# Moving the per-head norm and rotation of the query tiles in a two-layer hybrid decoder trunk

**Profile.** How to read it: one execution, slowest core, us unless ns; L and a number is a source line. 1 busy time by engine, 2 the same in 40 slices (tenths; PEclk the granted TensorE clock), 3 DMA queues, 4 the chain that set the end, 5 groups by cost and what they waited for, 6 DMA issues and landing times.

```text
span 2154.1 us, 25290 instructions
## 1 busy us (share of the span) xinstructions
PE 2001.4 (93%) x9560; PEld 1658.2 (77%) x9560; DVE 1562.7 (73%) x1931; ACT 1290.9 (60%) x1624; POOL 1.3 (0%) x10
## 2 busy tenths in 40 slices
PE   6998899979997998899949999999999999999998
PEld 6777777768877787777748878788787878878787
DVE  6557855554447467855558889898898988889897
ACT  4565464344435555464327777677776777777775
POOL 0000000000000000000000000000000000000000
PEclk9999998999998999998959999999999999999999
DMA  6344322435444344322369989899898989989892
GB/s 219 106 153 139 116 98 91 172 128 181 173 143 157 124 134 144 118 100 96 117 235 336 365 311 370 319 367 348 324 369 316 375 321 350 358 322 379 308 373 82
DMA packets 219992, 497.30 MB, mean 231 GB/s; under 512 B 8622, under 2 KB 14988, under 8 KB 219660
## 3 DMA queue, kind: packets, MB, share of 16 engines
q1 hardware_dynamic: 219916, 496.29, 63.9%
HBM read 495.22 MB, written 1.05 MB: 230 GB/s over the span
## 4 chain that ended last, share of the span: by engine, by line
PE 82%; DVE 11%; ACT 4%; issue 3%; PEldq 0%; DMA 0%; POOLq 0%; DVEq 0%; SPq 0%; POOL 0%; ACTq 0%
PE ps L812 12%; PE ps L814 11%; PE ps L813 11%; PE ps L869 6%; PE ps L870 6%; PE ps L871 6%; PE ps L803 4%; PE ps L805 4%; PE ps L804 4%; DVE w_lo L1483 3%; PE ps L1123 2%; DVE w_lo L1542 1%; PE ps L1133 1%; PE ps L783 1%; PE ps L912 1%
## 5 line engine op out<-in xcount | busy, mean ns | idle before, releaser
L1483 DVE TENSOR_TENSOR w_lo<-piece,w_hi 128x1024 fp32r<-128x1024 f32 (+1 forms) x742 | 854.8, 1212 | 119.4 <-ACT w_hi L1167 119.4
L1167 ACT ACTIVATE w_hi<-piece 128x1024 fp32r<-128x1024 f32 (+1 forms) x742 | 731.3, 1048 | 87.7 <-PE ps L805 37.9
L812 PE MATMUL ps<-w_hi,xg_hi 128*128 128x512 f32 x896 | 356.6, 398 | 19.8 <-POOLq L727 14.2
L814 PE MATMUL ps<-w_hi,xg_lo 128*128 128x512 f32 x896 | 351.6, 392 | 0.0
L813 PE MATMUL ps<-w_lo,xg_hi 128*128 128x512 f32 x896 | 351.4, 392 | 0.0
L1542 DVE TENSOR_TENSOR w_lo<-piece,mixer_hi 128x1024 fp32r<-128x1024 f32 (+1 forms) x192 | 229.4, 1214 | 165.5 <-ACT mixer_hi L1213 164.7
L1213 ACT ACTIVATE mixer_hi<-piece 128x1024 fp32r<-128x1024 f32 (+1 forms) x192 | 198.1, 1049 | 188.9 <-PE ps L871 159.5
L812 PEld LDWEIGHTS ps<-w_hi,xg_hi 128*128 128x128 f32 x896 | 169.8, 190 | 56.4 <-issue 22.7
L803 PE MATMUL ps<-w_hi,hid_hi 128*128 128x512 f32 x536 | 209.5, 391 | 1.5 <-DVE hid_lo L1517 1.5
L805 PE MATMUL ps<-w_hi,hid_lo 128*128 128x512 f32 x536 | 208.7, 389 | 0.0
L804 PE MATMUL ps<-w_lo,hid_hi 128*128 128x512 f32 x536 | 208.5, 389 | 0.0
(11 more groups left out here) (272 smaller groups left out, 2729.1 us busy)
## 6 DMA issues: line engine op xcount, KB each, us to landing
piece<-in_moe_w_gate SPq DMA_DIRECT2D x56, 2048.0 KB, 8.2
piece<-in_moe_w_up SPq DMA_DIRECT2D x56, 2048.0 KB, 7.9
piece<-in_moe_w_down SPq DMA_DIRECT2D x56, 2048.0 KB, 7.9
piece<-in_w_in SPq DMA_DIRECT2D x30, 2048.0 KB, 9.1
piece<-in_ffn_w_gate SPq DMA_DIRECT2D x5, 2048.0 KB, 7.6
piece<-in_ffn_w_up SPq DMA_DIRECT2D x5, 2048.0 KB, 7.6
piece<-in_ffn_w_down SPq DMA_DIRECT2D x5, 2048.0 KB, 7.9
piece<-in_w_br_ssd SPq DMA_DIRECT2D x4, 2048.0 KB, 7.6
```

The costliest lines, as they stand in the source:

```text
L812: pe.matmul(b, a_hi, hi[:, cs_], start=(kk == 0), stop=False)
L814: last = pe.matmul(b, a_lo, hi[:, cs_], start=False, stop=(kk == KD - 1))
L1167: act.activation(hi, slots[s][:, at_:at_ + n], ACT.Copy).then_inc(S["hi_made"], 1)
L1483: dve.tensor_tensor(w_lo[s][:, at_:at_ + n], slots[s][:, at_:at_ + n], hi.bitcast(F32), ALU.subtract).then_inc(S["lo_made"], 1)
```

**Timings so far.**

- device time, median of 3: 2151.67 us (2151.42 to 2151.72)
- the profiled execution: span: 2154.1 us
- TensorE busy: 2001.4 us, 93%
- VectorE busy: 1562.7 us, 73%
- ScalarE busy: 1290.9 us, 60%
- TensorE in the chain that ended last: 82%
- VectorE in that chain: 11%

**Task.**

```python
def mla_branch(lat, q_norm_g, w_uq, kv_norm_g, w_ukv, q_head_g, k_head_g):
    q_lat, kv_lat, k_pe = jnp.split(lat, [256, 384], axis=-1)
    q = (rms_norm(q_lat, q_norm_g) @ w_uq).reshape(bsz, s, 16, 96)
    kv = (rms_norm(kv_lat, kv_norm_g) @ w_ukv).reshape(bsz, s, 16, 128)
    k_nope, v = jnp.split(kv, [64], axis=-1)
    k = jnp.concatenate([k_nope, broadcast(k_pe)], axis=-1)
    q = rms_norm(q, q_head_g)            # per head, 96 numbers
    k = rms_norm(k, k_head_g)
    q = concat([q[..., :64], apply_rope(q[..., 64:], cos, sin)])
    k = concat([k[..., :64], apply_rope(k[..., 64:], cos, sin)])
    return causal_attention(q, k, v)
```

**Modification.** The norm and rotation of both query tiles are taken out of the place behind the state-space transposes and put, on VectorE, in front of the drain of bank yo0. ScalarE squares both query tiles right behind the last query copy and takes one root for both between the copies of kv0 and kv1. Two scratch areas hold the squares. The keys stay where they were, with their order against `merge` changed.

```diff
         def norm_pieces(i, step):
-            return min(NEEDED["yT_ssd11"] + 4 * i + step + 4, NEEDED["br_ssd11"] + MIXER_AHEAD)
+            if i < 2:
+                return NEEDED["q00"] + MIXER_AHEAD
+            return min(NEEDED["yT_ssd11"] + 4 * (i - 2) + step + 4, NEEDED["br_ssd11"] + MIXER_AHEAD)
...
                 for t in range(NT):
+                    for n in range(3):
+                        given(act, f"q{t}{n}")
+                    act.activation(squares[t], q[:, t, :], ACT.Square).then_inc(S["hsq_made"], 1)
+                for t in range(NT):
+                    if t:
+                        act.wait_ge(S["hmean_made"], 1)
+                        act.activation(rsh, ssh, ACT.Sqrt).then_inc(S["hroot_made"], 1)
                     for n in range(4):
                         b = by(take(act, f"kv{t}{n}"), h=2 * HD)
...
-                head_squares(0)
-                head_squares(1)
+                key_squares(0)
                 gate_panel("ssd", 1)
-                head_squares(2)
-                head_squares(3)
+                key_squares(1)
...
+                def head_sums(i):
+                    dve.wait_ge(S["hsq_made"], i + 1)
+                    link(dve.tensor_reduce(ssh[:, i % 2, :], by(squares[i] if i < 2 else tmp, h=QK), AX.X, ALU.add))
+                def key_sums(t):
+                    head_sums(2 + t)
+                    rest_mixer(norm_pieces(2 + t, 0))
+                    root_mean(ssh[:, t, :], QK, EPS, S["hmean_made"])
+                    dve.wait_ge(S["hroot_made"], t + 2)
+                    link(dve.reciprocal(rsh[:, t, :], rsh[:, t, :]))
+                def head_norm(i):
+                    src, t = (q, k)[i // 2], i % 2
+                    a = by(src[:, t, :], h=QK)
+                    link(dve.tensor_tensor(a, a, spread(rsh[:, t, :], QK), ALU.mult))
+                    rest_mixer(norm_pieces(i, 1))
+                    link(dve.tensor_tensor(a, a, repeat(gain_b[:, i // 2, :], HEADS), ALU.mult))
+                    rest_mixer(norm_pieces(i, 2))
...
+                    rest_mixer(norm_pieces(i, 3))
+                head_sums(0)
+                head_sums(1)
+                root_mean(ssh, QK, EPS, S["hmean_made"])
+                dve.wait_ge(S["hroot_made"], 1)
+                link(dve.reciprocal(rsh, rsh))
+                head_norm(0)
+                head_norm(1)
                 for g in range(2):
                     b = take(dve, f"yo{g}")
...
-                head_norm(0)
-                head_norm(1)
+                key_sums(0)
+                head_norm(2)
                 merge("ssd", 0)
                 keep_ahead(dve, "gate_ssd11")
-                head_norm(2)
+                key_sums(1)
+                head_norm(3)
                 merge("ssd", 1)
-                head_norm(3)
```

More of the change, by code:

```diff
@@ L395, in hybrid_trunk @@
         rsl = by(tiny(4), h=2)
-        ssh = tiny(16)
-        rsh = tiny(16)
+        ssh = by(tiny(32), h=HEADS)
+        rsh = by(tiny(32), h=HEADS)
         mx = tiny(4)
@@ L405, in hybrid_trunk @@
         lss = tiny(2)
+        squares = (tmp, vs.rearrange("p a b -> p (a b)")[:, 0:HEADS * QK])
         def cst(name, n):
@@ L1330, in gate_panel, with key_squares @@
                         give(f"gate_{br}{n}{t}", act.activation(gate[:, t, :], b, ACT.Sigmoid))
[L1332 to L1337, removed]
+                def key_squares(t):
+                    if t == 0:
                         act.wait_ge(S["kv_copied"], 8)
                         act.wait_ge(S["kpe_made"], 2)
[L1340 to L1346, removed]
+                    act.wait_ge(S["hnorm_made"], 2 + t)
+                    act.activation(tmp, k[:, t, :], ACT.Square).then_inc(S["hsq_made"], 1)
+                    lead_mixer(norm_pieces(2 + t, 0))
+                    act.wait_ge(S["hmean_made"], t + 2)
+                    act.activation(rsh[:, t, :], ssh[:, t, :], ACT.Sqrt).then_inc(S["hroot_made"], 1)
+                    lead_mixer(norm_pieces(2 + t, 3))
                 gate_panel("ssd", 0)
@@ L1638, in _ @@
                 sync()
+                def head_sums(i):
[14 more added lines that the diff above has]
+                    rest_mixer(norm_pieces(i, 2))
+                    x1, x2 = a[:, :, NOPE:NOPE + HALF_ROPE], a[:, :, NOPE + HALF_ROPE:QK]
+                    cs_, sn_ = repeat(cos[:, t, :], HEADS), repeat(sin[:, t, :], HEADS)
+                    r = tmp[:, 0:4 * HEADS * HALF_ROPE].rearrange("p (a h c) -> p a h c", a=4, h=HEADS)
+                    for j, (m, n) in enumerate(((x1, cs_), (x2, sn_), (x1, sn_), (x2, cs_))):
+                        mark(dve.tensor_tensor(r[:, j], m, n, ALU.mult))
+                    sync()
+                    mark(dve.tensor_tensor(x1, r[:, 0], r[:, 1], ALU.subtract))
+                    dve.tensor_tensor(x2, r[:, 2], r[:, 3], ALU.add).then_inc(S["hnorm_made"], 1)
+                    rest_mixer(norm_pieces(i, 3))
[6 more added lines that the diff above has]
+                head_norm(1)
                 for g in range(2):
```

**Forecast.** TensorE was taken to bound both stretches, pausing only for late lo pieces or banks. A loss of 10.5 less a gain of 7 is 3.5 us a layer, 7 in all: 2158 us, 8 times in 10 between 2150 and 2166.

**Outcome.** New time over old: 0.9979, so close to no change.

The kernel after the change takes 2147.77 us (median of 14 runs, 2143.1 to 2148.99) against 2152.09 us before (14 runs beside them, 2149.46 to 2154.26): ratio 0.9979, 95% interval 0.9971 to 0.9986. It is 4.3 us faster. The forecast was 2158 us, slower, with a range from 2150 to 2166.

A forecast was written before the change was run, and what follows sets the result against it.

The forecast's parts named there:

- The loss at the new place: In u1, lo pieces delayed by the query work make u1 end 9.5 us late, plus about 1 us if the clock falls.
- The gain at the close of the state-space branch: At the old place, query transposes and mixing stop waiting, br_ssd1's last piece comes later: net gain about 7 us a layer.
- The sum at the start of attention: Loss of 10.5 us less gain of 7 us leaves the kernel 3.5 us a layer slower.
- The step that failed: Behind u1, nothing waits on anything else until the branch closes, so its 9.5 us lateness is not won back.
- The counter-case: Lowered clock lifted through the branch's close and attention's start: 12 us a layer against 9.5, 2147 us; chance of faster 0.11.

**Why the prediction was wrong.**

The forecast was 2158 us, 6 us slower; measured was 2147.8, 4.3 us faster. It had two terms, a loss at the new place and a gain at the old one. Both were near; it failed in what it left out.

**The loss at the new place: right in its mechanism, some 1 to 2 us too large.** u1 is the second gating panel, and its lo pieces are the remainders of its weights that VectorE has to make before TensorE can go on. The forecast said that the first three would stand behind the first query multiply and the fourth behind both norms, and that u1 would end 9.5 us late, 10.5 with a lowered clock. In the trace after, TensorE waits 3.8 us for the first, where 4.6 were forecast, and 1.7 us for the fourth, which is waited for until 23.0 us behind the last query copy, where 23.7 were forecast. u1 ends 10.3 us late in layer one and 8.7 in layer two; 1.7 of the 10.3 lie ahead of the last query copy, where nothing was changed. With the pieces made ahead of the sums, and all query work left there, the kernel took 2136.1 us, 11.6 less, and u1 ended on time: what costs in that stretch is not VectorE's work, but the order of its program.

**The gain at the close of the state-space branch: right in its causes, forecast 1.4 to 1.8 us too large.** The forecast gave 7 us a layer: waits of 4.8 us ahead of the query transposes and 1.7 us ahead of the spatial mixing gone, the mixing nearer to full clock, less some 2 us for a later last piece of the branch's last product. The waits went, the mixing took 3.74 us in place of 5.83, the last piece was waited for 3.3 us in place of 1.3, and the stretch shrank by 5.2 and 5.6 us. What the mixing gained, other matmuls of the stretch lost again: TensorE was busy only 0.7 us less in it (60.7 us after, 61.4 before), with a clock of 0.91 and 0.89.

**The sum at the start of attention: right.** 3.5 us a layer behind were forecast, 5.2 (with the 1.7 that are not the change's) and 3.0 measured.

**The step that failed** is the sentence that nothing behind the lateness waits on anything else until the branch closes, so that it is not won back; the sum added the close of the branch, ended at attention's start and put attention at no change, without a reason. Attention, whose code is the same, went from 75.9 to 68.5 us in layer one and from 75.6 to 68.4 in layer two. It has the same matmuls and the same work on the other engines; TensorE's granted clock in it went from 0.88 to 1.00. That is the main cause of the measured outcome: 3 to 5 us a layer behind at its start, the new kernel is 2 to 4 us ahead at its end. This is one trace after and two before, and the second of those has attention at 75.8 and 75.0 us. In the timed runs it shows too, for the kernel as a whole: the granted clock is 0.963 to 0.967 in the 14 runs of the new kernel, and 0.956 to 0.962 in 42 runs of the old one. With spans of 2152 and 2148 us and mid values of 0.959 and 0.965, half speed lasts an estimated 176 us in the old and 150 us in the new; TensorE, if busy all that time, would do the work of 26 us in 13, an upper bound that covers the 4.3 us won and the 6 to 7 us forecast as lost.

**How thin the thread is.** In the tail of attention TensorE waits for the softmax of each pair of heads. Before the change it waited 1.62 us at one of these and its clock fell to half speed behind it, for up to 17 us; after, 1.26 us, and it stayed at full speed. With four tiny copies (0.32 us a layer) put on VectorE ahead of that place in the new kernel, the wait grew to 1.48 us, the clock fell, and the kernel took 2166.6 us, 18.8 more. In its trace attention took 74.2 us a layer in place of 68.5. That shows that this clock is worth more than the whole effect of the change. The long wait is not all that counts: in the variant with u1's pieces made ahead, the waits in the tail were the same as in the new kernel (1.26, 0.52 and 0.85 us), and behind the last of them its clock fell, 16 matmuls taking 3.51 us in place of 2.00.

**What made the old wait longer** is 0.29 us in which VectorE stood still at one instruction without a cause that the profile shows, in both layers of the three traces of kernels whose VectorE program is the old one (the old kernel twice, and once with extra matmuls on TensorE alone). In none of the seven traces with another VectorE program does it stand there. Moving the old program on by 20 idle-time copies removed it and brought attention to 71.5 us in the trace, but over ten runs the time was only 2.8 us lower, 2149.3 us, ratio 0.9993 with an interval of 0.998 to 1.0005. So the accident of position explains a part of the trace (4 of the 7 us in attention), and its share of the timed gain is not settled.

**What it was not, and what stays open.** A higher clock in attention does not need the query work gone from the old place: with the query work at both places the kernel took 2163.6 us, 11.6 more than before, and attention took 71.8 us at 0.95. Nor is it enough that the work is gone: without any query norm it also took 71.8 us at 0.95. Nor is it the time at which attention begins alone: moved by 20 copies, the old program began it at 281.3 us in place of 281.2 and took 71.5 us. A test with filler matmuls in the waits of the tail brought the clock in attention to nearly the same in both kernels (0.95 and 0.98 in layer one), and the old kernel took 2152.2 and the new 2150.6 us: the lead shrank from 4.3 to 1.5 us, where 4 to 8 us behind was expected. Over the whole run the clock still differed there (about 0.962 and 0.967), so this neither proves nor refutes that the new kernel would be slower at an equal clock. Why the new kernel keeps 1.00 through attention, and four variants without the 0.29 us only 0.95, stays open.

**The counter-case.** The forecast named as its strongest other side that the lowered clock might be lifted through the close and attention's start, for 2147 us. The time is the measured one by luck, as the place is not: in the close the clock went from 0.89 to 0.91 only, and 5.4 of the 7.4 us that attention gained in layer one stood in its tail. A chance of 0.11 for that side was too small: the trace before showed 0.88 over a stretch of 76 us in which TensorE was 94% busy, which is 18 us at half speed, and a change that shifts this stretch by microseconds puts that sum at stake.

The Trainium skill, in "TensorE: Matmul & The Clock Gate", section "What's actually happening", says that the lower of the clock's two levels is the default and that activity releases the higher one, and that the window of its monitor is free-running and does not start anew with a kernel. The traces show two such levels (1.90 and 1.08 us for the same eight matmuls). A free-running window would fit the same waits with a different clock behind them, and ten runs of one kernel that span 12 us; no run here shows that it is the reason.

**What to carry to other kernels.**

Where TensorE works in short bursts between small waits, read the granted clock of that stretch before trusting any sum of waits. Here such a stretch of some 70 us gave 7 us a layer where no line of it was changed (0.88 to 1.00), and took 6 us a layer for 0.32 us put ahead of one wait (1.00 to 0.90), so several microseconds either way belong in the range. When work is moved on an in-order engine, look at which small deliveries now stand behind it (here three pieces of weights: making them ahead of the moved work, and the fourth inside it, took 11.6 us off), and after a surprising result compare the same stretches, cut at the same instructions, before looking for a cause in the code that changed.

**What the runs showed of the hardware.**

- 0.32 us of VectorE time a layer cost 18.8 us in the whole, nearly 30 times as much; in the trace TensorE's clock was 0.90 in attention in place of 1.00, and 0.91 in place of 0.95 in the stretch behind it.
- The same waits ahead of the same matmuls can be followed by either clock: behind waits of 1.26, 0.52 and 0.85 us the last 16 matmuls of attention took 2.00 us in one kernel and 3.51 in another.
- VectorE can stand 0.28 to 0.30 us at one instruction, in each pass of the loop over the layers, with no wait that the profile shows; the stop is not there when 20 instructions are put in ahead. The Trainium skill, in "Runtime: NRT & Kernel Launch", section "Instruction fetch mechanics", says that instructions are streamed in blocks and that crossing a block's boundary is mostly hidden. That would fit a stop tied to a place in the program; no run here shows that it was a boundary.
- Extra matmuls in TensorE's waits are no sure remedy: 56 of them a layer brought the old kernel's clock in attention from 0.88 to 0.95 and 0.98, and its time from 2153.2 to 2152.2 us, within the interval of no change.
